# Hybrid mixer block: three row-owned projections read as plain row blocks beside the convolutions, fills in two chunks, attention and merge gates in the last two

**Trace summary.** One profiled execution on the slowest core, in us unless ns is written; L12 is line 12 of the kernel. 1 busy time (PEld: TensorE's weight loads), 2 busy tenths in 40 slices (PEclk: granted clock), 3 DMA queues, 4 the chain that ended last, 5 costly groups with the idle time before them and its releaser, 6 DMA issues.

```text
span 504.0 us, 7908 instructions; the slowest of 8 cores (492.8 to 504.0 us)
## 1 busy us (share of the span) xinstructions
PE 471.2 (94%) x3089; PEld 337.9 (67%) x3089; DVE 252.5 (50%) x685; ACT 181.4 (36%) x306; POOL 130.9 (26%) x102
## 2 busy tenths in 40 slices
PE   0879999999978999999999999999999989999995
PEld 0768868888866999999877887777357423443331
DVE  1773546758789881258624686348951511000311
ACT  4635646655764423432333322432224300001200
POOL 5521113444675352115541041111300100000000
PEclk9989999999987999999999999999999888888887
DMA  8693325566755133261520801999999999999950
GB/s 214 136 260 118 108 61 148 144 166 173 209 142 150 38 85 85 44 168 42 107 62 3 235 16 27 293 317 340 332 320 323 272 352 323 344 329 313 342 199 21
DMA packets 62630, 92.75 MB, mean 184 GB/s; under 512 B 5505, under 2 KB 46578, under 8 KB 62594
## 3 DMA queue, kind: packets, MB, share of 16 engines
q1 hardware_dynamic: 62594, 92.26, 62.3%
HBM read 91.99 MB, written 0.26 MB: 183 GB/s over the span
## 4 chain that ended last, share of the span: by engine, by line
PE 67%; DVE 13%; issue 12%; SPq 3%; DMA 3%; POOL 1%; ACT 1%; DVEq 0%; POOLq 0%; ACTq 0%
PE ps L1534 21%; PE ps L1576 12%; PE ps L1552 12%; PE ps L1896 6%; PE ps L1713 5%; PE ps L1505 3%; PE ps L1673 2%; PE ps L1621 1%; DMA alog<-in_a_log 1%; DVE ps L1351 1%; PE ps L1683 1%; PE ps L1522 1%; DMA raw<-in_w_in 1%; DVE prod L1361 1%; SPq L717 1%
## 5 line engine op out<-in xcount | busy, mean ns | idle before, releaser
L775 POOL TENSOR_TENSOR w_lo<-raw,w_hi 128x1024 fp32r<-128x1024 f32 x22 | 54.7, 2485 | 71.8 <-ACT w_hi L884 71.8
L1534 PE MATMUL ps<-hl,w_hi 128*128 128x512 f32 x224 | 69.3, 391 | 1.0 <-DVE hl L1135 1.0
L1552 PE MATMUL ps<-w_hi,hl 128*128 128x256 f32 x280 | 52.6, 287 | 0.0
L1159 DVE SCALAR_TENSOR_TENSOR cv<-ps,prm,cv 128x511 f32<-128x511 f32 (+5 forms) x72 | 43.9, 614 | 16.1 <-ACT cv L915 14.0
L1534 PE MATMUL ps<-hl,ext_hi 128*128 128x512 f32 x160 | 49.7, 392 | 0.0
L1534 PEld LDWEIGHTS ps<-hl,w_hi 128*128 128x128 f32 x224 | 41.6, 188 | 10.4 <-issue 1.2
L1552 PEld LDWEIGHTS ps<-w_hi,hl 128*128 128x128 f32 x280 | 43.8, 191 | 0.6 <-issue 0.5
L1534 PE MATMUL ps<-hl,w_lo 128*128 128x512 f32 x112 | 43.7, 390 | 0.0
L1552 PE MATMUL ps<-w_lo,hl 128*128 128x256 f32 x140 | 39.9, 285 | 0.0
L884 ACT ACTIVATE w_hi<-raw 128x1024 fp32r<-128x1024 f32 x25 | 26.5, 1059 | 24.1 <-PE ps L1552 13.2
L1534 PEld LDWEIGHTS ps<-hl,ext_hi 128*128 128x128 f32 x160 | 29.5, 188 | 5.9
(11 more groups left out here) (352 smaller groups left out, 956.7 us busy)
## 6 DMA issues: line engine op xcount, KB each, us to landing
raw<-in_w_in SPq DMA_DIRECT2D x40, 512.0 KB, 5.3
raw_ext<-in_w_in SPq DMA_DIRECT2D x12, 512.0 KB, 6.1
raw_late<-in_w_in SPq DMA_DIRECT2D x8, 512.0 KB, 10.9
raw_head<-in_w_in SPq DMA_DIRECT2D x7, 512.0 KB, 5.2
kv<-in_w_branch_a SPq DMA_DIRECT2D x5, 512.0 KB, 15.1
raw_late<-in_w_gate SPq DMA_DIRECT2D x5, 512.0 KB, 13.5
raw_late<-in_w_up SPq DMA_DIRECT2D x5, 512.0 KB, 19.1
kv<-in_w_down SPq DMA_DIRECT2D x5, 512.0 KB, 17.3
```

Of the source, the lines that this page charges most:

```text
L775: pool.tensor_tensor(split_of(n, 1), raw_of(n), split_of(n, 0), ALU.subtract)\
L1159: last = dve.scalar_tensor_tensor(out=cv[:, u % 2, tap:n], in0=src[:, 0:n - tap], scalar=prm[:, col:col + 1], in1=cv[:, u % 2, tap:n], op0 ...
L1534: last = pe.matmul(ps[:, bank, :], slot(b, wl, k * P, P), hl[:, k, xl, :], start=(k, n) == (0, 0), stop=(k, n) == (KT - 1, 2))
L1552: last = pe.matmul(dst(at), hl[:, k, xl, t * P:(t + 1) * P], slot(first + s, wl, n * WIDE, WIDE), start=(s, n, m) == (0, 0, 0) and at % 2 ...
```

**Timings so far.**

| | before |
|---|---|
| median of 3 runs | 505.46 us (504.82 to 523.78) |
| profiled execution | 505.72 us, span 504.0 us |
| PE / PEld busy | 471.2 us (94%) / 337.9 us (67%) |
| DVE / ACT / POOL busy | 252.5 us (50%) / 181.4 us (36%) / 130.9 us (26%) |
| DMA | 92.75 MB, 184 GB/s over the span |
| chain that ended last | PE 67%, DVE 13%, issue 12%, DMA 3%, POOL 1% |
| mean granted clock, cores 0 to 7 | 0.979, 0.980, 0.977, 0.980, 0.977, 0.983, 0.940, 0.940 |

**Reference program.**

```python
h  = rms_norm(x)                          # (512, 1024)
gq, gk, gv, gz, ga, gb, fq, fk, fv, ff, fo, mga, mgb = split(h @ w_in)   # 1024 wide each, but ga, gb, ff
cq, ck, cv = split(silu(causal_conv4(concat(gq, gk, gv))))
o_a = gated_delta_rule(l2(cq), l2(ck), cv, decay(ga), sigmoid(gb))       # 8 heads of 128, in chunks
o_a = rms_norm_per_head(o_a) * gdn_norm_w * silu(gz)
o_b = forgetting_attention(fq, fk, fv, log_sigmoid(ff)) * sigmoid(fo)    # 16 heads of 64
y   = sigmoid(mga) * (o_a @ w_branch_a) + sigmoid(mgb) * (o_b @ w_branch_b)
x   = x + y @ w_out
x   = x + (silu(h2 @ w_gate) * (h2 @ w_up)) @ w_down,   h2 = rms_norm(x)
out = rms_norm(x)
```

**Patch.** The projections fq, gz and fo are no longer split and computed in blocks of 256 columns: each becomes two items of four row blocks in plain float32 within the first phase. The 24 blocks go through a ring of five buffers (`spare`, `probs`, `pT`, `Yn`, `Vb`). gz moves there from chunk 3, and its Silu is taken later from a copy. Behind the last convolution stand now gz's second item and both of fo. The fills fv and six of the eight fk blocks are shared evenly between chunks 0 and 1; the last two fk blocks are in chunk 2. The attention runs in chunks 2 and 3, four pairs in each, one pair at a time in bank 7; the row blocks of the two merge gates run beside it in bank 6. Six blocks of w_branch_b stand at the end of chunk 3. The row blocks' buffers are taken in another order.

```diff
+    plains, PLAIN = [], ("fq", "gz", "fo")
+
+    def plain_item(kind, n, col):
+
+        at = w_in[0].rearrange("(k p) n -> p k n", p=P)
+        plains.extend(at[:, k, col:col + D] for k in range(n * HALF, (n + 1) * HALF))
+        return Item(kind, n, len(plains) - HALF, HALF)
+
+    own_items = [("gq", n, GQ) for n in range(D // WIDE)] + [(kind, n, col) for kind, col in (("fq", FQ), ("gz", GZ),
+                                                                                                ("fo", FO))
+                                                             for n in range(2)]
     phase1, left = [], list(own_items)
-    TAIL, ALONE_CONVS = 4, 5
+    TAIL, ALONE_CONVS = 2, 5
+
+    def own_item(kind, n, col):
+
+        return plain_item(kind, n, col) if kind in PLAIN else wide_item(kind, n, (w_in, col))
+
     for m, (n, col) in enumerate(conv_items):
         phase1.append(item("conv", n, narrow(w_in, col)))
         due = (len(own_items) - TAIL) * (m + 1 - ALONE_CONVS) // (len(conv_items) - ALONE_CONVS)
         while len(own_items) - len(left) < due:
-            kind, k, at = left.pop(0)
-            phase1.append(wide_item(kind, k, (w_in, at)))
-    for kind, k, at in left:
-        phase1.append(wide_item(kind, k, (w_in, at)))
+            phase1.append(own_item(*left.pop(0)))
...
-    posts = [row_block(w_in, n, col) for col in (GZ, MA, MB) for n in range(KT)]
+    posts = [row_block(w_in, n, col) for col in (MA, MB) for n in range(KT)]
...
-    LACED = NP // 2
-    parts = [("fill", n, TT * 3 * KT) for n in range(NV)]
-    for m in range(NP):
-        if m % LACED == 0:
-            parts += [("fill", NV + n, 3 * KT) for n in range(m, m + LACED)]
-        if m % 2 == 0:
...
-    LACES = (9, 14, 9, 14, 9, 14, 9, 9, 9, 20)
-    SHARES = ((11, 21, 75, 118, 9, 13, 9, 13, 9, 13, 9, 9, 9, 15), (13, 24, 80, 126) + LACES, (10, 20, 62, 100) + LACES)
-    quota = [share * sum(cost for cost, _ in stream) / sum(map(sum, SHARES)) for some in SHARES for share in some]
...
+    COST = dict(fv=1, fk=2, score=13, turn=8, pv=8, own=7)
+    KEPT = KT - 2
+    SHARE = (11, 21, 76, 120, 9, 13, 9, 13, 9, 13, 9, 9, 9, 15)
+    TIMETABLE = (
+        (("fill", 6),),
+        (("score", 1), ("fill", 10)),
+        (("fill", 8), ("turn", 1), ("fill", 6), ("pv", 1), ("fill", 10)),
+        (("fill", 8), ("score", 1), ("own", 3), ("turn", 1), ("own", 1), ("pv", 1), ("own", 1)),
+        (("score", 1),), (), (("turn", 1),), (), (("pv", 1),), (),
+        (("score", 1),), (), (("turn", 1), ("own", 1)), (("pv", 1),),
+
+        (("own", 1),),
+        (("score", 1), ("own", 1)),
+        (("own", 3), ("turn", 1), ("own", 1), ("pv", 1)),
+        (("score", 1), ("own", 2), ("turn", 1), ("own", 1), ("pv", 1), ("score", 1)),
+        (), (("own", 1),), (("turn", 1),), (), (("pv", 1),), (("score", 1),),
+        (("turn", 1),), (("pv", 1),), (), ())
...
+    early = sum(whole * COST[fills[n].kind] for n, whole in passes_of[:NV + KEPT])
+    due = gone = 0
+    for n in range(2 * NPOINT):
+        due += SHARE[n % NPOINT] * early / (2 * sum(SHARE))
+        count = 0
+        while gone < due - 1e-6:
+            gone += COST[fills[fill_steps[begun["fill"] + count][0]].kind]
+            count += 1
+        point((("fill", count),))
+    for wanted in TIMETABLE:
+        point(wanted)
+    assert len(points) == TT * NPOINT and begun == dict(fill=len(fill_steps), score=NP, turn=NP, pv=NP, own=2 * KT)
...
-    OWN_FILLS = (2, 1, 8, 8, 0, 0, 0, 1, 0, 0, 2, 2, 6, 0)
-    EARLY, NSLOT = 36, 40
-    post_pos = [i % EARLY if i < 2 * EARLY else (i - EARLY) % NSLOT for i in range(NPOST)]
...
+    B_FILLS = 6
+    NSLOT = 40
+    FREED = list(range(20)) + [20, 0, 1, 2, 3, 4, 21, 22, 23, 24, 25, 26, 27, 5, 6, 7, 8, 9, 10, 11, 28, 12, 13, 14,
+                               29, 15, 30, 31, 32, 37, 38, 33, 34, 35, 36]
...
+        def plain_slot(b):
+
+            return (spare[:, 0, :], flat(probs[:, :, :]), flat(pT[:, :, :]), flat(Yn[:, :, :]), flat(Vb[:, :, :]))\
+                [b % len(plain_loaded)]
...
+        ATT, GATES = 7, 6
+
+        def key_bank(n):
+
+            return 6 + n % 2 if n < KEPT else GATES
...
-            for b in range(BASE_RAW, ALONE + 11):
+            def load_plain(b):
+
+                past(sp_, plain_done, b + 1 - len(plain_loaded))
+                sp_.dma_start(plain_slot(b), plains[b]).then_inc(plain_loaded[b % len(plain_loaded)], 16)
+
+            begun_loads = BASE_RAW
+            for it in phase1:
+                if it.kind not in PLAIN:
+                    upto = ahead_of(it.last) + 1
+                    for b in range(begun_loads, upto):
+                        load(b)
+                    begun_loads = upto
+                else:
+                    for b in range(it.first, it.last + 1):
...
+                        load_plain(b)
+            for b in range(begun_loads, ALONE + 10):
...
+            def take_gates(n):
+
+                kind = n // KT
+                if n % KT == KT - 1:
+                    act.wait_ge(block_done, NBLOCK + n + 1)
+                    act.activation(nat[:, 0, kind * T:(kind + 1) * T], ps[:, GATES, :], ACT.Copy)\
+                        .then_inc(gate_taken, 1)
...
-                    act.wait_ge(block_done, NBLOCK + KT)
-                    for s, rows in enumerate((LO, UP)):
-                        act.activation(nat[UP, 1, s * T:(s + 1) * T], ps[rows, 6, :], ACT.Silu)\
-                            .then_inc(gates_ready, 1)
...
-                    m = own_of[i]
-                    dve.wait_ge(half_copied, m + 1)
-
-                    past(dve, own_turned, turn_of[i] - 1)
-                    if it.kind == "gq":
...
-            def paired(dst, first, lhs):
-
-                for s in range(2):
-                    low_done(pe, first + s)
-                    for n in range(HALF):
-                        for wl in range(2):
-                            last = pe.matmul(dst, lhs(s * HALF + n), slot(first + s, wl, n * WIDE, WIDE),
-                                             start=(s, n, wl) == (0, 0, 0), stop=(s, n, wl) == (1, HALF - 1, 1))
-                    last.then_inc(block_done, 1)
+            def plain_unit(bank, it):
+
+                for n, b in enumerate(range(it.first, it.last + 1)):
+                    at = b % len(plain_loaded)
+                    pe.wait_ge(plain_loaded[at], 16 * (b // len(plain_loaded) + 1 + plain_before[at]))
+                    k = it.n * HALF + n
+                    for s, rows in enumerate((LO, UP)):
+                        last = pe.matmul(ps[rows, bank, :], h_own[:, k, :], plain_slot(b)[:, s * T:(s + 1) * T],
+                                         start=k == 0, stop=k == KT - 1)
+                    last.then_inc(plain_done, 1)
...
-                for kind, bank in enumerate((6, 7, 6, 4)):
+                for kind, bank in enumerate((GATES, GATES, 4)):
                     if kind == 0:
-                        pe.wait_ge(own_split, 3)
+                        pe.wait_ge(own_split, 2)
+                        pe.wait_ge(fill_taken, 2 * NV + KT)
+                    if kind == 1:
+                        pe.wait_ge(gate_taken, 1)
+                    if kind == 2:
                         pe.wait_ge(b_mul, 2 * NP)
-                    if kind == 2:
-                        pe.wait_ge(gates_ready, 3)
-                    if kind == 3:
                         pe.wait_ge(qs_ready, 4)
                     for n in range(KT):
-                        yield both_halves(bank, kind * KT + n, (h_plain if kind < 3 else bT)[:, n, :],
+                        yield both_halves(bank, kind * KT + n, (h_plain if kind < 2 else bT)[:, n, :],
...
-                while c < LAST and spent[0] < points[c * len(OWN_FILLS) + j][0]:
-                    next(filling)
-                    spent[0] += 1
-                if c == LAST:
-                    for _ in range(OWN_FILLS[j]):
-                        next(own_filling)
+                wanted, here = points[c * NPOINT + j]
+                attending = [(kind, n) for kind, n, _ in here if kind in ("score", "turn", "pv")]
+                for kind, count in wanted:
+                    for _ in range(count):
+                        if kind == "fill":
+                            next(filling)
+                        elif kind == "own":
+                            next(own_filling)
+                        else:
+                            dict(score=score, turn=turn_probs, pv=weigh_values)[kind](attending.pop(0)[1])
...
+                    for _ in range(B_FILLS):
+                        next(own_filling)
...
```

More of the change, by code:

```diff
@@ L88, in hybrid_block @@
         while len(own_items) - len(left) < due:
-            kind, k, at = left.pop(0)
-            phase1.append(wide_item(kind, k, (w_in, at)))
-    for kind, k, at in left:
-        phase1.append(wide_item(kind, k, (w_in, at)))
+            phase1.append(own_item(*left.pop(0)))
+    for some in left:
+        phase1.append(own_item(*some))
```

(116 more changed lines are left out.)

161 lines of the change are left out of this document (82 added, 79 removed).

**Predicted.** The prediction took TensorE's order to bound the kernel nearly everywhere the change acts, except behind the last convolution and in the last two chunks' row loops. Sum: 505.5 - 2 - 2 - 3 + 1 = 499.5 us, range 491 to 508.

**Effect.** New time over old: 1.054, so slower.

The kernel after took 534.78 us (median of 4 runs, 533.82 to 548.08) where the kernel before took 506.57 us beside it (504.82 to 523.78, 4 runs): ratio 1.054, 95% interval 1.042 to 1.066. It is slower by over 5%. The profiled execution took 533.91 us, with a span of 532.1 us on its slowest core.

The account below looks back on a forecast made before the run.

Parts of the forecast that it names:

- The strongest way to slower: Starved five-buffer ring, 6 us in the first phase; serial attention, 5 us in the chunks: 510 us; over 2% slower: 0.10.
- Chunk 2, "3 us gained": Chunk 2 (57.2 us): about 6 us less TensorE work, partly offset by attention in VectorE's row loop and serial pairs.
- Chunk 3, "1 us lost": Chunk 3: gz (7.9 us) swapped for four pairs whose minima and multiplies land in VectorE's row loop; 1 us lost.
- First phase, "chunk 0 begins 2 us earlier": Behind the last convolution: 21 us before, then three plain items, about 12 us, without splits; chunk 0 starts 2 us earlier.
- some waiting: Behind the last convolution: waiting for the five-buffer ring beside three plain items, given no size of its own.
- Chunks 0 and 1, 2 us gained in chunk 1: Chunk 0 keeps its load; chunk 1 loses attention pairs and gains fills, its load falling a little: 2 us gained.
- Tail, 4 MB less and an earlier prefetch "buy nearly nothing": Tail: with PE busy for all 20 us, 4 MB off the stream and earlier prefetch should buy nearly nothing.

Follow-up runs that it names:

- the kernel after once more: The kernel after, unchanged, run again on the same chip as the other runs: 533.54 and 535.19 us, ratio 1.060 to the kernel before.

**Why the prediction was wrong.**

The main cause of the slowdown is TensorE's clock. The new timetable gives TensorE too little work in the last two chunks; it pauses (3.3 us at the end of chunk 2's row loop, 3.0 and 3.7 us in chunk 3's), the granted clock falls from 1.00 (2.4 GHz) to 0.50 (1.2 GHz), and it stays at half for about 26 us in chunk 2 and for 7 and 28 us in chunk 3 while TensorE is the busy engine (core 7). Chunks 2 and 3 together grew by 34 us (core 0). With matmuls that nothing reads put into the pauses the clock stayed at 1.00 there, chunk 2 took 55.8 for 66.0 us and the second part of chunk 3, behind its row loop, took 25.7 for 38.1 us, and the kernel took 519.35 us where the kernel after took 534.36 us beside it: 22.6 us of the stage times, 15 us of the median. The other 12 us of the 34 are left with the clock held. They lie in chunk 3, where the attention now runs one pair at a time; how much of them is the attention's and how much the unread matmuls' own is not shown. The other way round, a pause of 5.5 us put into the kernel before halved its clock there and made it 521.8 for 506.9 us, about half of that growth by attention steps that slid into chunk 3's start.

The Trainium skill, page "TensorE: Matmul & The Clock Gate", Part 1, says of the two levels that the throttled state is the default and that activity releases it. The traces here agree as far as the fall goes: 0.50 behind the kernel's pauses in chunks 2 and 3, and 1.00 in the same stretches once the pauses were filled. They don't show that activity as the profile counts it releases it soon: TensorE was busy for 26.00 of 26 us at 0.50 (core 7, 320 to 346 us).

Point by point:

- **The strongest way to slower was named, and its mechanism was not.** The prediction put it at 510 us: the five buffers of the first phase's row blocks starve (6 us), and attention done one pair at a time stalls TensorE's queue in the last two chunks (5 us). The starved buffers were real and near in size (7.5 us up to chunk 0). The stalls were real too, and under-sized: 12 us in chunks 2 and 3 with the clock held. What turned them into 34 us was the clock, which the sum held fixed.
- **Chunk 2, "3 us gained": this step failed, by 12 us.** The prediction counted 6 us of work taken off TensorE, and 3 us of it as gain. TensorE's work in chunk 2 was not only load, it was also what kept the clock up to the end of VectorE's row loop. Chunk 2 grew by 8.8 us. With the clock held it did gain, 1.4 us, in spite of 3.6 us of unread matmuls on its chain.
- **Chunk 3, "1 us lost": this step failed, by some 25 us.** The prediction set the eight row blocks that go (7.9 us) against four attention pairs that come. The row loop's part grew by 10.0 us. VectorE waits in it for score, exponential, turn and weighted values of one pair before it can do the multiply and the next pair's minimum: with one pair moved out of the loop, and the clock held, the stretch fell from 38.1 to 30.4 us (it also has fewer unread matmuls on its chain then, so the pair's part is not measured by itself). That moved the cost and did not end it (chunk 2 and the second part of chunk 3 took 6.5 us more on core 1), so the whole gained next to nothing. The second part grew by 15.5 us, of which 12.4 us went when the clock was held. Two cores of one execution of the kernel after ran this part in 37.9 us and, where the clock came back sooner, in 29.3 us, and their spans were 531.0 and 522.4 us. With the old schedule put back, two cores ran it in 31.4 us at half clock and in 23.1 us at full clock.
- **First phase, "chunk 0 begins 2 us earlier": this step failed.** It began 7.5 us later. The price of an item of four row blocks was well sized (3.58 us where 3.94 us was taken). What was under-sized was the wait for the five buffers through which the blocks pass: three items in a row need 12 blocks, five are there, and the next can be issued only as those are used. The wait also took the clock down: three of the blocks ran at half clock, 1.9 to 2.0 us each where others took 1.0 to 1.1 us. With the items set apart, so that only one stands behind the last convolution, chunk 0 began at 161.7 to 164.7 us, about 6 us earlier. The wait was in the sum only as "some waiting", with no price.
- **Chunks 0 and 1, 2 us gained in chunk 1: right in sign,** 4.3 us for the two in fact, 3.3 us of it in chunk 1.
- **Tail, 4 MB less and an earlier prefetch "buy nearly nothing": the outcome held, the reason did not for cores at full clock.** The prediction read a window of core 7 with PE busy for all of its 20 us; that core ran at 0.81 there. Core 0 ran at 1.00 and was held up by the weights. Its windows of before show it:

```profile
460.00:480.00 20.00, 14.03 (x68) 4.38 (x64) 2.89 (x6) 0.47 (x1) 0.00 (x0) 1.00 1.01 339
480.00:498.00 18.00, 8.76 (x40) 2.84 (x38) 2.38 (x6) 0.91 (x4) 0.56 (x1) 0.88 0.31 103
```

  The rest behind chunk 3 took 106.3 us before and 100.1 us after on such a core. With the old schedule and 4 MB less in the stream it was 106.1 us on a core at full clock, and 98.5 us on a core of the same execution whose chunk 3 ran 8.3 us longer at half clock. So what was gained here is mostly that the slower chunks gave the transfers time.

That the new schedule is the main fault, and not the row blocks in the first phase, was shown by putting the old schedule back behind them: chunk 2 then took 56.8 to 56.9 us and chunk 3's row loop 27.5 us on all eight cores, as in the kernel before. The row blocks have a smaller share. Chunk 0 began some 6 us later with them, and without gz's blocks in chunk 3 TensorE paused 2.7 us there, behind which four of the eight cores fell to half clock; that kernel took 526.5 us (519.9 at the shortest) where the kernel before took 520.9 us (510.0 at the shortest) beside it. What stays open is how the residue splits once the clock is held (511.9 us at best, with over 9 us of unread matmuls on the chain): a schedule with two pairs side by side and no pauses in the last two chunks was not tried.

**What to carry to other kernels.**

Work given to TensorE while another engine holds the chain is not free to be taken away: where it left a pause of 3 us here, the work behind the pause ran at half clock for up to 28 us. Before moving filler work, go through the stretches in which another engine sets the time, add up what TensorE has left in each, and look at the granted clock by window and not at its mean. A stage is also to be judged on several cores: a core at a lower clock hides that another waits for its transfers.

**What the runs showed of the hardware.**

- The half clock outlasts its cause: 3.3 us of pause, then 26 us at 0.50 with PE busy in all of them (core 7, chunk 2), while in the kernel before with a pause of 5.5 us put in it lasted some 12 us (core 0). In the first it rose behind a row of small products and 16 of 128x128; in the second, projection matmuls of 512 columns stood between the small products. Whether that is the reason is not shown.
- The clock falls or not by core within one execution: behind a pause of 2.7 us, the same on all, core 0 ran at 0.50 from 380 to 390 us and core 1 at 1.00 (the old schedule put back). It also comes back by core: behind the same 3.7 us and the same instructions after some 8 us on core 0 and 28 us on core 1 (the kernel after once more). Pauses of 0.7 and 1.2 us in the kernel before left it at 1.00.
- A third value stands in the tail of core 7 of the kernel before: 0.81 from 400 to 480 us, at PE busy for 19 or 20 of 20 us, while core 0 had 1.00 in the same windows. The Trainium skill, page "TensorE: Matmul & The Clock Gate", Part 1, tells of a limiter that takes a whole die to 13/16 of its clock under dense matmuls on three or more of its cores. The value agrees and the reach does not: cores 6 and 7 were at 0.81, cores 4 and 5 of the same die at 1.00. No run here varied the number of busy cores.
- Loads of 512 KB into the five buffers, issued 0.9 us apart from 149.3 us on, let TensorE go on at 153.0, 156.3, 159.3, 161.8 and 163.0 us (core 7), so up to 3.2 us apart, with the DMA engines at a share of 1.00 and 248 to 283 GB/s from 152 to 160 us. The stream behind chunk 3 runs at some 330 GB/s, which is 1.6 us a block.
